# The first input tile of a layer's token half: matmuls with the rounded input ahead of those with its lower part

## The diff under test

For the first block of each half, `lead_block` takes the place of `half_block`. It waits for the rounded part of input tile 0 alone and runs the eight matmuls with it (four output tiles, w_lo and w_hi); then it waits for the lower part of tile 0 and runs the four matmuls with it; then it waits for tile 1 and runs its twelve as before. The number of matmuls and the data stay the same. The small matmuls of `aside` now stand between the output tiles of input tile 1.

```diff
+            def mm_part(out, parts, cuts, start):
+
+                for i, (w, x) in enumerate(parts):
+                    for a, b, c0 in cuts:
+                        pe.matmul(out[:, c0 + a:c0 + b], w, x[:, a:b], start=start and i == 0, stop=False)
...
+            def lead_block(name, s, x, begin_tile, hi_wait, h_wait, cuts=None, aside=None):
+
+                slot = BLK0[name] % RING
+                w_h, w_l = own_room[name] if name in own_room else (w_hi, w_lo)
+                cuts = [(*half(s, name), COL2)] if cuts is None else cuts
+                w_ready(BLK0[name])
+                hi_wait()
+                xh, xl = x(0)
+                for m in range(4):
+                    begin_tile(m)
+                    mm_part(PS[:, m, :], ((wtile(w_l, slot, 0, m), xh), (wtile(w_h, slot, 0, m), xh)), cuts, True)
+                h_wait(0)
+                for m in range(4):
+                    mm_part(PS[:, m, :], ((wtile(w_h, slot, 0, m), xl),), cuts, False)
+                h_wait(1)
+                xh, xl = x(1)
+                for m in range(4):
+                    last = mm3(PS[:, m, :], wtile(w_h, slot, 1, m), wtile(w_l, slot, 1, m), xh, xl, cuts, False, False)
+                    if aside is not None:
+                        aside(m)
+                return last
...
+                    cut = None if cuts is None else [cuts[s]]
                     for b in range(2 if s else 4):
-                        last = half_block(name, b, s, 2, 2 * b, x, b == 0, b == 3,
-                                          begin_tile=begin_tile if b == 0 else None,
-                                          h_wait=h_wait, cuts=None if cuts is None else [cuts[s]],
-                                          aside=None if s else (lambda m: beside(b, m)))
+                        aside = None if s else (lambda m: beside(b, m))
+                        if b == 0:
+                            last = lead_block(name, s, x, begin_tile, lambda: pe.wait_ge(hi1_ok, tile1(l, s, 0)),
+                                              h_wait, cut, aside)
+                        else:
+                            last = half_block(name, b, s, 2, 2 * b, x, False, b == 3,
+                                              h_wait=h_wait, cuts=cut, aside=aside)
...
-                    last = half_block(name, b, s, 2, 2 * b, hx(S2), b == 0, b == 3,
-                                      begin_tile=begin_tile if b == 0 else None, h_wait=h_wait)
+                    if b == 0:
+                        last = lead_block(name, s, hx(S2), begin_tile, lambda: pe.wait_ge(hi_ok[s], h_base + 1), h_wait)
+                    else:
+                        last = half_block(name, b, s, 2, 2 * b, hx(S2), False, b == 3, h_wait=h_wait)
```

## The program it belongs to

```python
def reference(x, c, ...):
    # first block: modulated layer norms, two attentions, gated merge, conv FFN
    h = layer_norm(x) * (1 + sc1) + sh1
    ...
    mix = merged @ w_out
    x = layer_norm(alpha * x + (1 + g1) * mix, ln1_g, ln1_b)
    h = layer_norm(x) * (1 + sc2) + sh2
    u = causal_depthwise_conv(h @ w_up, conv_w, conv_b)      # "up_a"
    x = layer_norm(alpha * x + (1 + g2) * ((silu(a) * val) @ w_down), ln2_g, ln2_b)
    # second block, on meta tokens + x
    m = mla_mixer(rmsnorm(h), w_dqkv, ...)                   # "dqkv"
    h = h + rmsnorm(m)
    h = h + rmsnorm(conv_ffn(rmsnorm(h), w_up, ...))         # "up_b"
    h = h + rmsnorm(pool_mixer(rmsnorm(h), ...))
    h = h + rmsnorm(conv_ffn(rmsnorm(h), w_up, ...))         # "up_c"
    return h[:, 16:]
```

## Baseline

| | before |
|---|---|
| median of 3 executions | 2032.05 us (2031.34 to 2034.52) |
| profiled execution, its own time | 2034.8 us |
| its span, first to last instruction | 2033.0 us |
| TensorE (PE) matmul busy | 1989.8 us, 98% |
| VectorE (DVE) busy | 858.6 us, 42% |
| ScalarE (ACT) busy | 850.2 us, 42% |
| GpSimd (POOL) busy | 842.0 us, 41% |
| mean granted TensorE clock, share of full speed | 0.995 |
| TensorE's part of the chain that ended last | 88% |

### Its profile

The page is one execution under the profiler, slowest core; times in us unless marked ns, Lnnn a source line. Parts: engine busy times, 40 slices in busy tenths (PEclk is TensorE's granted clock), DMA queues, the critical chain, the costliest instruction groups (busy, mean ns, idle before and its releaser), DMA issues.

```text
span 2033.0 us, 35674 instructions
## 1 busy us (share of the span) xinstructions
PE 1989.8 (98%) x13510; PEld 1801.2 (89%) x13514; DVE 858.6 (42%) x1585; ACT 850.2 (42%) x1364; POOL 842.0 (41%) x506
## 2 busy tenths in 40 slices
PE   8999999999999999999999999999999999999997
PEld 6888888889877778999877989999999889999997
DVE  6964540228534340065677263333301663333102
ACT  3333433334644342255577453444323544443322
POOL 1536424450443444515565434433442244334442
PEclk9999999999999999999999999999999999999999
DMA  8932002230322223303100212222221112222321
GB/s 321 343 137 91 17 17 94 93 106 30 103 93 83 93 90 118 125 22 115 63 1 1 84 45 93 91 93 83 94 102 64 63 53 93 93 83 85 112 94 53
DMA packets 54958, 184.49 MB, mean 91 GB/s; under 512 B 6992, under 2 KB 10320, under 8 KB 54864
## 3 DMA queue, kind: packets, MB, share of 16 engines
q1 hardware_dynamic: 53024, 180.97, 26.3%
q10 hardware_dynamic: 1840, 2.19, 0.3%
HBM read 181.03 MB, written 2.10 MB: 90 GB/s over the span
## 4 chain that ended last, share of the span: by engine, by line
PE 88%; DVE 6%; ACT 2%; issue 2%; DMA 1%; POOL 1%; SPq 1%; DVEq 0%; ACTq 0%; POOLq 0%
PE PS L792 72%; PE PS L1096 2%; PE PS L910 2%; PE PS L989 1%; PE PS L958 1%; PE PS L874 1%; PE PS L901 1%; DMA ada_w<-ada 1%; PE PS L1042 1%; PE PS L1187 1%; PE PS L1199 1%; DVE work L3034 1%; PE PS L1586 1%; DVE H_lo L3140 1%; DVE work L3118 1%
## 5 line engine op out<-in xcount | busy, mean ns | idle before, releaser
L1632 POOL TENSOR_TENSOR w_lo<-w_raw,w_hi 128x1024 fp32r<-128x1024 f32 x263 | 640.2, 2441 | 947.8 <-ACT w_hi L1837 919.3
L1837 ACT ACTIVATE w_hi<-w_raw 128x1024 fp32r<-128x1024 f32 (+2 forms) x299 | 287.2, 979 | 675.9 <-PE PS L792 622.0
L792 PE MATMUL PS<-H_hi,w_lo 128*128 128x256 f32 (+3 forms) x1960 | 519.6, 320 | 5.6 <-DVE H_lo L3140 4.8
L792 PE MATMUL PS<-H_lo,w_hi 128*128 128x256 f32 (+3 forms) x1960 | 514.9, 317 | 0.0
L792 PE MATMUL PS<-H_hi,w_hi 128*128 128x256 f32 (+3 forms) x1960 | 514.1, 317 | 0.0
L3034 DVE SCALAR_TENSOR_TENSOR work<-PS,vec,work 128x512 f32<-128x512 f32 (+4 forms) x264 | 187.3, 751 | 434.6 <-ACT work L2136 425.0
L792 PEld LDWEIGHTS PS<-H_hi,w_lo 128*128 128x128 f32 x1960 | 324.0, 189 | 41.5 <-DVE work L3034 8.0
L792 PEld LDWEIGHTS PS<-H_hi,w_hi 128*128 128x128 f32 x1960 | 324.6, 189 | 25.5
L792 PEld LDWEIGHTS PS<-H_lo,w_hi 128*128 128x128 f32 x1960 | 324.3, 189 | 24.6
L792 PE MATMUL PS<-mid_hi,w_lo 128*128 128x256 f32 (+2 forms) x968 | 228.7, 294 | 0.0
L792 PE MATMUL PS<-mid_hi,w_hi 128*128 128x256 f32 (+2 forms) x968 | 226.9, 292 | 0.0
(11 more groups left out here) (395 smaller groups left out, 3049.8 us busy)
## 6 DMA issues: line engine op xcount, KB each, us to landing
w_raw<-stream SPq DMA_DIRECT2D x289, 512.0 KB, 3.3
ada_w<-ada SPq DMA_DIRECT2D x48, 512.0 KB, 7.0
X<-xT SPq DMA_DIRECT2D x8, 256.0 KB, 5.6
yT<-X SPq DMA_DIRECT2D x16, 128.0 KB, 1.7
rel_raw<-rel ACTq DMA_DIRECT2D x4, 256.0 KB, 2.8
vec<-vecs ACTq DMA_DIRECT2D x1, 390.0 KB, 3.7
sin_t<-rope ACTq DMA_DIRECT2D x1, 264.0 KB, 3.0
cos_t<-rope ACTq DMA_DIRECT2D x1, 132.0 KB, 2.5
```

The lines of the kernel that those rows point to most:

```text
L792: last = pe.matmul(out[:, c0 + a:c0 + b], w, x[:, a:b], start=start and i == 0, stop=stop and i == 2)
L1632: gp.tensor_tensor(w_lo[:, o], w_raw[:, o], w_hi[:, o].bitcast(F32), ALU.subtract)\
L1837: return act_.activation(out, in_, ACT.Copy, scale=scale)
```

## A guess before measuring

TensorE, busy 98% of the span, was taken as the bound. Gains of 0.45 + 0.5 + 0.2 + 0.2 = 1.35 us, less some 0.15 us, left 1.2 us: 2030.8 us, between 2028.8 and 2033.3.

## Measured

Run time stayed within half a per cent, up by 0.39%.

The kernel became slower: 2040.32 us (median of 6 executions, 2039.88 to 2042.98) against 2032.72 us for the kernel before beside it. The ratio is 1.0039, with a 95% interval of 1.0028 to 1.0049, so about 7.6 us were lost.

The account below looks back on a forecast made before the run.

Parts of the forecast that it names:

- What bounds the place: Whole kernel: TensorE bounds it, busy 98% of the span; the change can only gain a piece of waits for tiles 0 and 1.
- First halves: nothing kept: First halves of the layers: nothing gained, as TensorE waits again for tiles timed by VectorE, or for squares.
- The mean-spreading matmuls nine matmuls later, 0.15 us: Between input tiles: the mean-spreading matmuls come nine matmuls later, taking some 0.15 us off the gain.
- Second halves of the first two layers: 0.45 and 0.5 us kept: First up-projection keeps about 0.45 us of 1.0 us earlier arrival, limited by tile 3; down-projected attention input about 0.5 us.
- Second halves of the later up-projections: 0.2 us each: Tile 6 waits behind GpSimd's 2.40 us weight split; ScalarE's order lets it come only about 0.2 us earlier in each.
- The way to a slower kernel: Both later up-projections: earlier weight split lands on an earlier subtraction, costing 2.40 us each, nothing gained, 2036.9 us; slower 0.04.

## Afterwards

### Why the prediction was wrong

The prediction said 2030.8 us, between 2028.8 and 2033.3, with 0.88 on no change; the kernel took 2040.32 us against 2032.72 us. The main cause of the loss is the release of the second weight block in the second halves of the two later up-projections. TensorE gave it back so early that ScalarE had rounded it before GpSimd had finished splitting the first block; GpSimd ran the two splits end to end, 4.96 us; and VectorE's subtraction for the last input tile (the one that makes its lower part) took 2.57 us instead of 0.41 us, with TensorE waiting 1.87 us for it, where it had not waited before. With the new order in these two second halves alone, the kernel took 2039.52 us against 2032.89 us; with the full change and only that release put off until the last tile was made, it took 2035.15 us.

- **What bounds the place.** TensorE was said to be the bound, with 13.5 us of waits for lower parts in all, of which the change could gain a piece ahead of tiles 0 and 1. The waits were read rightly as the place, but taken as a stock to draw from. They rose to 20.2 us: the last tile of the two later up-projections added 1.87 us each, since TensorE's speed sets when weights come free, and where TensorE came earlier to a tile that VectorE made at its own time, the wait for it grew.

- **First halves: nothing kept.** This was right for VectorE's tiles: in the first up-projection TensorE waited 0.66 us for tile 2 and again 1.04 us for tile 3. In the two later up-projections, with the new order in the first halves alone, the layers' heads (their first four output tiles) changed by -0.05 and 0.00 us. The step missed a cost. In the first half of the attention input's down-projection the wait for tile 2 grew from 0.26 to 0.90 us, with 1.02 us for tile 3 behind it, and the granted clock then fell to half. All four traces with the new order there show it, with 1.8 to 1.9 us lost in that half, and neither of the two without does. That the longer wait brought the clock down fits these six traces, but no run took the wait away with the order kept. In the first up-projection the waits of 0.66 and 1.04 us were followed by half the clock in one of four traces.

- **The mean-spreading matmuls nine matmuls later, 0.15 us.** The term was undersized in one place and absent in another. In the first half of the down-projection VectorE stood idle 0.24 us for these matmuls, which it had not done before, and tile 2 and those behind it came 0.33 to 0.34 us later, in all four traces with the new order there; that is part of the longer wait for tile 2. In the first up-projection tile 3 was made at 486.47 us after and at 488.43 us before, in an execution that ran 1.96 us ahead there: no delay.

- **Second halves of the first two layers: 0.45 and 0.5 us kept.** In the down-projection this was right: TensorE waited 0.34 us for tile 3, and 0.41 to 0.45 us were kept in each of the three traces with the new order in that half. In the first up-projection the size came out near the forecast in the trace of the full change, 0.6 us, but by luck: tile 3 did not set it. TensorE waited again for tile 6, 1.83 us instead of 0.45 us, because VectorE's subtraction for it stood behind a weight split. That split came earlier by 0.6 us, and the granted clock differs ahead of it: 0.50 from 505.3 to 508.7 us before, full after. The two splits kept a gap there, 0.46 us, and tile 7's subtraction took 0.41 us. In the two other traces with the new order in that half, half the clock followed that wait, and the layer's head lost 0.85 and 0.91 us.

- **Second halves of the later up-projections: 0.2 us each.** This step failed. It followed the first weight split and rightly found that ScalarE lets it come only a little earlier. It did not follow the second one. ScalarE began its rounding of the two blocks at 1197.05 and 1199.86 us before, 2.81 us apart, and a split takes 2.40 us: a gap of 0.41 us was left, and the last subtraction began in it. After, in a trace that ran 0.37 us later there, the first rounding began at 1197.11 us, where ScalarE's order holds it, and the second at 1199.24 us, when TensorE let go. They are 2.13 us apart, less than a split, and the gap is gone. Instead of gaining 0.2 us each, the layers' heads lost 4.39 and 3.36 us.

- **The way to a slower kernel.** It was named near the place, with a price of 2.40 us in each of the two layers and 2036.9 us in all, but for the first split on an earlier subtraction, and with a chance of 0.04. It was the second split on the last subtraction. The clock was missing from that price: with the full clock behind the late tile one layer's head lost 1.87 us, with half the clock 4.26 us.

That VectorE and GpSimd block each other is seen in the subtractions: 0.41 us where it began ahead of a split, 2.50 and 2.57 us where a split was running, to 0.28 us after that split's end. The Trainium skill, "SBUF — State Buffer", section "Who interferes with whom", says that a VectorE instruction with two SBUF inputs contends with a GpSimd instruction that reads SBUF, and that the order of issue decides which of the two blocks the other. The trace agrees: the subtraction reads two SBUF tiles; begun 0.20 us ahead of the second split it took 0.41 us, and begun 0.25 us behind that split's start it took 2.57 us.

So the loss is two late tiles, about 6.6 us by the run of those two second halves alone, and a smaller piece in the first halves. That smaller piece is seen in the traces but is not clear of the noise in the times: the new order in all first halves alone took 2034.89 us against 2032.89 us, ratio 1.0005 (0.9995 to 1.0014).

### What to carry to other kernels

When an engine is let go earlier, follow everything that it releases, and not the first release alone: two releases with different last conditions move by different amounts, and the distance between them can be what matters. Where GpSimd and VectorE work on SBUF side by side, look for short VectorE instructions that sit in gaps between long GpSimd ones; a change of 0.7 us in the distance of the two roundings that let GpSimd start cost 1.87 us in a layer at the full clock, and 3.4 to 4.4 us where half the clock came with it. A buffer that isn't needed soon can be released later at little cost: with one release put off, the kernel took 2035.15 us instead of 2040.32 us.

### What the runs showed of the hardware

- With the new order in the second halves of the two later up-projections alone, nearly the same pair of waits (1.19 and 1.87 us, 1.19 and 1.86 us) came with a full clock (1.00) in one layer and with half the clock (0.52 over 7 us) in the other, in one and the same execution. The price of the late tile was thus 1.87 us or 4.26 us.
- A lower clock can cost nothing. Before, TensorE ran at half rate in the first half of the last up-projection (granted clock 0.50 from 1628.3 to 1635.1 us); after, the granted clock there was 1.00, and VectorE's instructions were as far behind the kernel before at the end of that half as at its start (4.81 and 4.82 us), since TensorE next waited for the squares of the second half's norm, 0.39 us in both traces.
